# One weight buffer for a whole fp32 three-block program, with loads begun by the stage before

**Profiler page.** How to read it: one execution, slowest core, us unless ns; L and a number is a source line. 1 busy time by engine, 2 the same in 40 slices (tenths; PEclk the granted TensorE clock), 3 DMA queues, 4 the chain that set the end, 5 groups by cost and what they waited for, 6 DMA issues and landing times. The chain is left out here.

```text
span 3961.2 us, 41731 instructions
## 1 busy us (share of the span) xinstructions
PE 3140.9 (79%) x15811; PEld 2183.8 (55%) x15811; DVE 1129.2 (29%) x1919; ACT 866.2 (22%) x1623; POOL 708.1 (18%) x729
## 2 busy tenths in 40 slices
PE   6577886987778799988879767888849986788884
PEld 5366663956666687867856553333328864333331
DVE  3431552240112212333638440000034444100002
ACT  2401652113221332011431211111121142111112
POOL 0200440003331342000024011111112332111111
PEclk9888897998889899989966878898869998888887
DMA  3023110203322332222100248999942203799995
GB/s 99 19 65 87 46 39 9 82 1 85 85 75 64 85 97 88 85 85 75 54 1 1 75 172 325 402 398 400 396 169 86 75 1 123 319 397 394 398 403 214
DMA packets 249231, 601.49 MB, mean 152 GB/s; under 512 B 39221, under 2 KB 203571, under 8 KB 224412
## 3 DMA queue, kind: packets, MB, share of 16 engines
q1 hardware_dynamic: 238236, 583.12, 40.5%
q0 software_dynamic: 10880, 16.83, 1.3%
HBM read 594.58 MB, written 24.16 MB: 156 GB/s over the span
## 5 line engine op out<-in xcount | busy, mean ns | idle before, releaser
L2242 PE MATMUL bank<-moe_raw,ex_xT 128*64 128x512 f32 x2048 | 555.5, 704 | 154.2 <-DMA moe_raw<-in_moe_w_up 152.0
L223 PE MATMUL bank<-hT_hi,cut_hi 128*128 128x512 f32 x1248 | 502.3, 402 | 149.0 <-POOL cut_lo L1503 77.2
L223 PE MATMUL bank<-hT_lo,cut_hi 128*128 128x512 f32 x1248 | 497.5, 399 | 0.0
L223 PE MATMUL bank<-hT_hi,cut_lo 128*128 128x512 f32 x1248 | 496.7, 398 | 0.0
L2242 PEld LDWEIGHTS bank<-moe_raw,ex_xT 128*64 128x64 f32 x2048 | 187.5, 162 | 474.7 <-issue 470.8
L223 PEld LDWEIGHTS bank<-hT_hi,cut_hi 128*128 128x128 f32 x1248 | 240.2, 193 | 206.8 <-POOL cut_lo L1503 78.7
L2329 DVE TENSOR_TENSOR ex_h<-ex_gate,bank 64x512 f32<-64x512 f32 x64 | 44.1, 690 | 992.9 <-ACT ex_gate L2292 992.9
L1503 POOL TENSOR_TENSOR cut_lo<-raw,cut_hi 128x2048 fp32r<-128x2048 f32 x46 | 211.1, 4590 | 611.1 <-ACT cut_hi L1522 611.1
L256 DVE CAST cut_hi<-raw 128x2048 fp32r<-128x2048 f32 (+1 forms) x118 | 118.0, 1000 | 618.5 <-PE bank L223 488.2
L223 PEld LDWEIGHTS bank<-hT_lo,cut_hi 128*128 128x128 f32 x1248 | 240.2, 192 | 54.5 <-issue 1.4
L223 PEld LDWEIGHTS bank<-hT_hi,cut_lo 128*128 128x128 f32 x1248 | 239.8, 192 | 53.9
(11 more groups left out here) (488 smaller groups left out, 4672.8 us busy)
## 6 DMA issues: line engine op xcount, KB each, us to landing
moe_raw<-in_moe_w_gate SPq DMA_DIRECT2D x64, 2048.0 KB, 13.8
moe_raw<-in_moe_w_up SPq DMA_DIRECT2D x64, 2048.0 KB, 18.3
moe_raw<-in_moe_w_down SPq DMA_DIRECT2D x64, 2048.0 KB, 9.3
raw<-in_w_in SPq DMA_DIRECT2D x26, 1024.0 KB, 5.4
raw<-in_w_ffn_in SPq DMA_DIRECT2D x44, 512.0 KB, 4.9
raw<-in_ssd_w_in SPq DMA_DIRECT2D x20, 1024.0 KB, 5.4
raw<-in_attn_w_qkv SPq DMA_DIRECT2D x18, 1024.0 KB, 5.0
raw<-in_w_in SPq DMA_DIRECT2D x24, 512.0 KB, 4.4
```

The costliest lines, as they stand in the source:

```text
L223: last = nc.tensor.matmul(out, a(pa, k), b(pb, k), start=(k == 0 and n == 0), stop=(k == total - 1 and n == len(TERMS) - 1))
L2242: last = nc.tensor.matmul(GU[s][rows, :], xT[:, s, k * ER:(k + 1) * ER], raw[:, s, which, k * HID:(k + 1) * HID], start=(k == 0), stop=(k ...
```

**Starting point.**

- median of 3 runs: 3959.74 us (3959.22 to 3969.52)
- profiled execution: 3963.14 us, span 3961.2 us, mean granted TensorE clock 0.867
- TensorE matmul busy: 3140.9 us, 79% of the span
- VectorE, ScalarE, GpSimd busy: 1129.2, 866.2, 708.1 us
- DMA: 601.49 MB, mean 152 GB/s

**Reference program.**

```python
def hybrid_layer(x, ...):
    h = rms_norm(x, norm_g[0])
    proj = h @ w_in
    (lru_x, lru_g, nsa_q, nsa_kv, nsa_gate, gla_q, gla_k, gla_v, gla_og, gla_lr,
     merge_logit) = jnp.split(proj, cuts, axis=-1)
    ...
    gates = jax.nn.sigmoid(merge_logit.reshape(B_, S_, N_BRANCH, D_))
    merged = (gates[:, :, 0] * (y_a @ w_branch[0])
              + gates[:, :, 1] * (y_b @ w_branch[1])
              + gates[:, :, 2] * (y_c @ w_branch[2]))
    x = x + rms_norm(merged @ w_out, norm_g[1])
    h = rms_norm(x, norm_g[2])
    gt, up = jnp.split(h @ w_ffn_in, 2, axis=-1)
    x = x + rms_norm((jax.nn.silu(gt) * up) @ w_ffn_out, norm_g[3])
```

**Patch.** One tensor `raw` of 16 KB a partition is kept for the whole program, with a view for each kind of stage. A list of openings holds the first loads of each projection in order; the stage before issues them once its own last weights have been read, and their semaphores live on into the stage that waits for them. Three buffers of the scans are moved into `raw`, and the next opening is then issued when the scan is through. The branch splits, and that of the merged sum, run beside products inside the stage that uses them. In `gated` the subtraction for `lo` moves from GpSimd to VectorE. In `project_model` the last three rows of weights are walked row tile by row tile, so tile t of the result ends before t+1 begins. In the tails GpSimd's additions move to VectorE, and in the layer norm the scaling and the bias become one VectorE instruction.

```diff
     for sem in RESTING:
         nc.release_semaphore(sem)
+    sems = [*sems, *also]
     for sem in sems:
         nc.gpsimd.sem_clear(sem)
     RESTING[:] = sems
+
+
+class Opening:
+
+
+    def __init__(self, nc, loads):
+        self.loads, self.loaded = loads, [nc.alloc_semaphore(f"opening_{nc.next_id()}") for _ in loads]
+
+    def begin(self, sp):
+        for load, loaded in zip(self.loads, self.loaded):
+            load(sp, loaded)
+
+
+def next_opening(nc, K):
+
+    now = K.opening
+    loads = next(K.openings, None)
+    K.opening = loads and Opening(nc, loads)
+    return now, K.opening
+
+
+def opening_columns(K, w, *columns):
+    return [lambda sp, sem, s=s, at=at: sp.dma_start(K.raw_columns[:, s], w[:, :, at:at + CW]).then_inc(sem, 16) for s, at in enumerate(columns)]
+
+
+def opening_rows(K, w):
+    return [lambda sp, sem, s=s: sp.dma_start(K.raw_rows[:, s, :], w[s * P:(s + 1) * P, :]).then_inc(sem, 16) for s in range(3)]
+
+
+def opening_gated(K, load):
+    return [lambda sp, sem, s=s: load(sp, K.raw_gated[:, s], s, sem) for s in range(2)]
+
+
+def all_openings(K, A):
+
+    w_in = A.w_in[0].rearrange("(k p) m -> p k m", p=P)
+    w_ssd = A.ssd_w_in_2[0].rearrange("(k p) m -> p k m", p=P)
+    yield opening_columns(K, w_in, C_LRU_X, C_LRU_G)
+    yield opening_columns(K, w_in, C_KV, C_KV + CW)
+    yield [lambda sp, sem, s=s: load_heads(w_in, 0, s)(sp, K.raw_columns[:, s], 0, sem) for s in range(2)]
+    yield opening_columns(K, w_in, C_GLA_Q, C_GLA_Q + CW)
+    yield opening_columns(K, w_in, C_GLA_V, C_GLA_V + CW)
+    for b in range(3):
+        yield opening_gated(K, load_branch(A, b))
+    yield opening_rows(K, A.w_out[0])
+    yield opening_gated(K, load_ffn(A))
+    yield opening_rows(K, A.w_ffn_out[0])
+    yield opening_columns(K, w_ssd, SI, SI + CW)
+    yield opening_columns(K, w_ssd, 0, CW)
+    yield opening_rows(K, A.ssd_w_out_2[0])
+    yield opening_columns(K, A.attn_w_qkv_2[0].rearrange("(k p) m -> p k m", p=P), 0, CW)
+    yield opening_rows(K, A.attn_w_o_2[0])
...
@@ -347,22 +385,33 @@
         return i * total + (credit + sum(tiles[:c]) - tiles[c - 1])
+    now, then = next_opening(nc, K)
+    raw, w_loaded = K.raw_columns, now.loaded
     with ExitStack() as mem:
-        raw = mem.enter_context(nc.sbuf_tensor(f"raw_{nc.next_id()}", [P, 2, kt, CW], F32))
         cut = Pair(mem, nc, f"cut_{nc.next_id()}", [P, 2, kt, CW])
-        with stage(nc, "w_loaded0", "w_loaded1", "w_rounded", "w_split", "products", "read_out", *beside.names) as (
-                block, (w0, w1, w_rounded, w_split, products, read_out, *beside.sems)):
-            w_loaded = [w0, w1]
+        with stage(nc, "w_rounded", "w_split", "products", "read_out", *beside.names, also=w_loaded) as (
+                block, (w_rounded, w_split, products, read_out, *beside.sems)):
             @block.sync
             def _(sp):
                 def run(c, job, i):
                     sp.wait_ge(w_split, i * n + c + 1)
                     job.load(sp, raw[:, c % 2], i, w_loaded[c % 2])
-                    if c == 1:
-                        beside.loads(sp)
-
-                sweep(sp, run)
+
+                beside.loads(sp)
+                for c in range(2, n):
+                    run(c, (lead or jobs)[c], 0)
+                if lead:
+                    with sp.Fori(1, 1 + passes) as i:
+                        for c, job in enumerate(jobs):
+                            run(c, job, i)
+                elif passes > 1:
+                    with sp.Fori(1, passes) as i:
+                        for c, job in enumerate(jobs):
+                            run(c, job, i)
+                if begin:
+                    sp.wait_ge(w_split, n * (first + passes) + 2)
+                    then.begin(sp)
             @block.vector
             def _(dve):
...
@@ -431,22 +480,25 @@
     on_pool = None
...
+def project_model(nc, K, w, kt, x, tail, fresh=None):
     SLOTS = 3
     with ExitStack() as mem:
-        raw = mem.enter_context(nc.sbuf_tensor(f"raw_{nc.next_id()}", [P, SLOTS, D], F32))
+        now, then = next_opening(nc, K)
+        raw, w_loaded = K.raw_rows, now.loaded
         cut = Pair(mem, nc, f"cut_{nc.next_id()}", [P, SLOTS, D])
-        with stage(nc, *[f"w_loaded{s}" for s in range(SLOTS)], "w_rounded", "w_split", "products", "done", *tail.names) as (block, sems):
-            w_loaded, (w_rounded, w_split, products, done, *tail.sems) = sems[:SLOTS], sems[SLOTS:]
+        with stage(nc, "w_rounded", "w_split", "x_rounded", "x_split", "products", "done", *tail.names, also=w_loaded) as (
+                block, (w_rounded, w_split, x_rounded, x_split, products, done, *tail.sems)):
             @block.sync
             def _(sp):
-                for k in range(kt):
-                    if k >= SLOTS:
-                        sp.wait_ge(w_split, k - SLOTS + 1)
+                for k in range(SLOTS, kt):
+                    sp.wait_ge(w_split, k - SLOTS + 1)
                     sp.dma_start(raw[:, k % SLOTS, :], w[k * P:(k + 1) * P, :]).then_inc(w_loaded[k % SLOTS], 16)
                 tail.loads(sp)
+                if then:
+                    sp.wait_ge(w_split, kt)
+                    then.begin(sp)
             @block.vector
             def _(dve):
...
@@ -456,24 +508,42 @@
                     if k >= SLOTS:
                         dve.wait_ge(products, k - SLOTS + 1)
                     split_weights(nc, dve, raw[:, s, :], cut.hi[:, s, :], cut.lo[:, s, :], w_rounded, k + 1).then_inc(w_split, 1)
+                    if fresh is not None:
+                        dve.wait_ge(x_rounded, k + 1)
+                        nc.vector.tensor_tensor(x.lo[:, k, :], fresh[:, k, :], x.hi[:, k, :].bitcast(F32), ALU.subtract).then_inc(x_split, 1)
                 tail.vector(dve, done)
             @block.tensor
...
-                for k in range(kt):
+                def add(t, half, k):
+                    return product(nc, K.bank[2 * t + half], lambda part, k: part_of(x, part)[:, k, t * P:(t + 1) * P],
+                                   lambda part, k: part_of(cut, part)[:, k % SLOTS, half * 512:(half + 1) * 512], 1, k, kt)
+
+                def ready(k):
                     pe.wait_ge(w_split, k + 1)
+                    if fresh is not None:
+                        pe.wait_ge(x_split, k + 1)
+
+                for k in range(kt - SLOTS):
+                    ready(k)
                     for t in range(TT):
                         for half in range(2):
-                            last = product(nc, K.bank[2 * t + half], lambda part, k: part_of(x, part)[:, k, t * P:(t + 1) * P],
-                                           lambda part, k: part_of(cut, part)[:, k % SLOTS, half * 512:(half + 1) * 512], 1, k, kt)
+                            last = add(t, half, k)
+                    last.then_inc(products, 1)
+                for t in range(TT):
+                    for k in range(kt - SLOTS, kt):
+                        if t == 0:
+                            ready(k)
+                        for half in range(2):
+                            last = add(t, half, k)
                             if k == kt - 1:
                                 last.then_inc(done, 1)
-                    if k < kt - 1:
-                        last.then_inc(products, 1)
                 tail.tensor(pe)
             @block.scalar
             def _(act):
+                for k in range(0 if fresh is None else kt):
+                    nc.scalar.activation(x.hi[:, k, :], fresh[:, k, :], ACT.Copy).then_inc(x_rounded, 1)
                 tail.scalar(act, done)
             if tail.on_pool:
...
                 nc.vector.scalar_tensor_tensor(out=self.term[:, t, :], in0=self.product(t), scalar=stat[:, 0, 0, t:t + 1], in1=self.g[:, :],
                                                op0=ALU.mult, op1=ALU.mult).then_inc(scaled, 1)
+                dve.wait_ge(scaled, t + 1)
+                nc.vector.tensor_tensor(K.x[:, t, :], K.x[:, t, :], self.term[:, t, :], ALU.add).then_inc(added, 1)
             if self.g_next is not None and 1 <= step <= TT:
                 t = step - 1
                 dve.wait_ge(squared2, t + 1)
...
+            if step >= 3 and isinstance(self.dst, Pair):
+                t = step - 3
                 dve.wait_ge(rounded, t + 1)
                 hi, lo = tile_columns(self.dst.hi, t, self.sort), tile_columns(self.dst.lo, t, self.sort)
                 for k in range(KD if self.sort else 1):
@@ -651,9 +723,9 @@
         return tile.rearrange("p k (j r) -> p k r j", r=TT) if self.sort else tile
...
-            if 1 <= step <= TT:
-                t = step - 1
-                act.wait_ge(inverted, t + 1)
-                act.wait_ge(shifted, t + 1)
-                nc.scalar.activation(K.x[:, t, :], K.x[:, t, :], ACT.Copy, scale=self.rstd[:, t:t + 1]).then_inc(scaled, 1)
-            if step >= 3 and step - 3 < TT and self.dst is not None:
-                t = step - 3
```

(159 more changed lines are left out.)

7 lines of the change are left out of this document (3 added, 4 removed).

**Estimate beforehand.** TensorE was taken to bound the kernel inside stages and to idle between them; merge 54 and 8 us, openings 90 and FFN 2 us, ends 22 us sum to 176 us, discounted to 148 us: 3812 us, between 3770 and 3860.

**After the run.** Faster: a run takes 3.6% less time than it did.

The changed kernel takes 3822.22 us (median of 4 runs, 3821.00 to 3828.23) against 3961.82 us of the kernel before, measured with it. The ratio is 0.9639, with a 95% interval of 0.9623 to 0.9655: 139.6 us less.

A forecast was written before the change was run, and what follows sets the result against it.

The forecast's parts named there:

- Gain only between stages, none in the loops: Steady loops: only 4 of GpSimd's 46 subtractions were waited for, so the split is hidden there and no gain was expected.
- strongest way to a slower end: Gated loops: VectorE delays bank release by 2.29 us in each of 46 tiles; 4065 us if openings give nothing; slower 0.03.
- Merge: Three branches: stand-alone split goes, leaving a barrier, 1.92 us rounding and 2.29 us subtraction; 18 us less each, 54 us.
- Split ahead of the output projection: Before the output projection: the stand-alone split goes too, about 8 us less.
- Openings: Start of each projection: the wait for its first load, about 6 us with issue, goes; some 15 give 90 us.
- GpSimd's subtraction replaced by VectorE's: Weight split: VectorE's subtraction takes 2.29 us, GpSimd's 4.60 us; within the merge term in branches, 2 us at the FFN.
- Ends: Five ends: row tiles finishing one after another and additions on VectorE take 4 to 5 us from each, about 22 us.
- The discount of a sixth: Whole sum: 176 us cut to 148 us, since some idle time belongs to barriers and predecessors.
- Experts unchanged: Mixture-of-experts stretches: they stay as they were.

**Why the prediction was right in the total, and which steps missed.**

The main cause: the kernel got 139.6 us faster above all because TensorE waits less at stage boundaries for weights to land. With only the loads put back into their own stages the changed kernel took 3902.7 us, 80.5 us more, and TensorE's waits for split weights grew by 79.2 us, nearly the same amount. The other parts are worth less, each undone alone: the splits of the branches and of the merged sum beside products 26.2 us, the ends tile by tile 36.4 us, the subtraction on VectorE instead of GpSimd 15.9 us. The four add up to 159.0 us, more than the 139.6 us of the whole: two of them depend on each other, and one stage got 10.4 us slower (both below).

The forecast was 3812 us with a range of 3770 to 3860; it measured 3822.2 us. The mechanism held: waits between stages went, and the loops stayed as they were. That the total came within some 10 us is in part luck, since several terms missed in opposite directions. Step by step:

- **Gain only between stages, none in the loops: right.** TensorE's busy time is 3140.9 us before and 3143.1 us after. The first branch takes 76.2 and 76.1 us from its first to its last combined tile. So the strongest way to a slower end, VectorE delaying the release of banks in 46 tiles, did not happen: its 2.29 us per tile lie in idle time.
- **Merge, forecast 18 us for each of three branches, 54 us: too large.** The traces show 15.0, 14.1 and 13.8 us, 42.9 us. The step that failed took VectorE's idle time from 888.6 us on as the stage's own, with weights ready to be split from about 892 us on. But the stage ahead, which transposes the branch's output, was not over: ScalarE's last copies of it end at 895.80 us in the kernel before, and the first product follows 19.5 us later.

```profile
892.62 3.18 ACT L190 ACTIVATE y<-bank,vec 128x512 f32<-128x512 f32 x5 [0.17 <-PE bank L181]
...
915.31 0.80 PE L223 MATMUL bank<-hT_hi,cut_hi 128*128 128x512 f32 x1 [20.66 <-POOL cut_lo L1503]
```

  After the change it is 4.8 us (877.23 to 882.01 us). The idle time of one engine doesn't tell where a stage begins; TensorE's own wait comes close: 20.66 us before, 6.08 us after, 14.6 us.
- **Split ahead of the output projection, forecast 8 us: too large.** The traces show 16.1 us up to the first statistics of that tail, but 8.2 us of it go with the old order of products and 2.2 us with the load put back into its stage. With only the splits put back into stages of their own that point comes 4.4 us later.
- **Openings (first loads begun by the stage before), forecast 15 at 6 us, 90 us: too large.** There are sixteen; putting all of them back into their own stages costs 80.5 us, about 20 us of it in the three branches, whose loads the merge term already held: at least two of the fifteen were counted twice. The other thirteen are worth some 57 us of the 77.0 us between the traces of this run and of the changed kernel, 4.4 us each, less than the landing of 5.0 us alone. Nor is there one price: by TensorE's single waits in these two traces the four openings of output projections are worth 3.6 to 4.8 us each, the first of the linear attention 0.8 us, the others 4.9 to 6.7 us.
- **GpSimd's subtraction replaced by VectorE's, forecast 2.3 us in each branch within the merge term, and 2 us at the FFN: too small in the branches.** With only the subtraction back on GpSimd the kernel took 15.9 us more: by the traces 5.2, 3.9 and 5.5 us in the branches, 1.0 us at the FFN. With the branch split now on VectorE beside it, a subtraction on GpSimd blocks that split: eight instructions took 13.31 us instead of 4.90 us, and TensorE waited 5.3 us more for the branch's low parts. The Trainium skill, "SBUF — State Buffer", section "Who interferes with whom", says that a VectorE instruction with two SBUF inputs contends with a GpSimd instruction that reads SBUF, and that the ports these two engines share are an exclusive lock. The trace agrees, with 0.68 us that became up to 5.07 us beside subtractions of 4.5 to 5.2 us. In the kernel before, the split stage was over when GpSimd began (901.66 and 910.8 us in the first branch), so the two never met: the split beside products pays in full only with the subtraction on VectorE.
- **Ends, forecast 4 to 5 us at each of five, 22 us: too small.** With the ends as before the kernel took 36.4 us more, with only the order of products as before 21.0 us more. The forecast went by TensorE's wait of 58.6 us for x ahead of its transposes, and that is still 49.5 us after the change. What it hardly priced is the overlap: in the output projection, with the last three weight rows walked tile by tile, the first tile's statistics begin 12.2 us ahead of the last product instead of 3.8 us.
- **Not foreseen: a loss of 10.4 us in the scan of the linear attention.** Its instructions are the same, but TensorE's granted clock stayed lower for longer (last section).
- **The discount of a sixth.** The terms' 176 us were cut to 148 us (an exact sixth leaves 147 us) for idle time that belongs to barriers and predecessors. The merge and the openings held more of that than the 28 us, about 44 us between them; the ends, 14 us above their term, made up for part of it.
- **Experts unchanged: right.** From the router's logits to the first scaled row of the outcome the first layer's experts take 567.6 us before and 568.5 us after.

What stays open is the scan's slow clock. The scan took 88.2 to 88.3 us in six profiles: two of the changed kernel and those with the loads, the splits, the subtraction or the order of products as before. It was shorter in the kernel before (77.6 us) and with the ends as before (80.3 us), where the program up to the end of the scan is that of the changed kernel. No run here tells what sets it.

**What to carry to other kernels.**

Price a stage boundary by the bottleneck engine's own wait before its first instruction, and take from it only what runs one after another there: landing, rounding, subtraction, barrier. Count each boundary in one term only. Loads that need nothing from the stage before belong at its end; here that alone was worth 80.5 us of 139.6 us. Before putting two elementwise jobs side by side on VectorE and GpSimd, see whether both read two operands from SBUF: here they ran one after the other, and a split that was hidden beside products made TensorE wait.

**What the runs showed of the hardware that was not expected.**

A VectorE subtraction of two SBUF tiles, 0.68 us alone, took up to 5.07 us beside one of 4.5 to 5.2 us on GpSimd. The kernel before shows the same in its tails: scaling a 128x1024 tile by a row on VectorE took 1.28 us alone and up to 2.98 us while GpSimd's addition of 2.34 us ran.

The same matmuls ran at two clocks. In the scan of the linear attention the granted clock fell to 0.50 in both kernels, the lower of its two levels (1.2 GHz), after TensorE had worked through a projection at 1.00 and then waited about 2 us for VectorE's mask. Before the change it was low for about 7 us, after the change for about 31 us of the same scan; with the ends as before it was 14 us. Eight matmuls on the tile gla_keT that take 1.99 us at 1.00 took 3.78 us at 0.50. The stretches of the kernel before, and then after (window, its us, busy time and instructions by engine, granted clock, DMA share, GB/s):

```profile
795.00:820.00 25.00, 20.51 (x82) 13.00 (x83) 8.85 (x20) 5.50 (x4) 0.00 (x0) 0.86 0.01 3
820.00:840.00 20.00, 19.49 (x92) 12.22 (x91) 9.36 (x22) 2.66 (x10) 0.00 (x0) 1.00 0.00 1
```

```profile
767.00:801.00 34.00, 30.13 (x77) 17.02 (x78) 8.30 (x19) 5.20 (x3) 0.00 (x0) 0.56 0.01 2
801.00:821.00 20.00, 19.65 (x90) 12.67 (x91) 9.09 (x20) 2.52 (x9) 0.00 (x0) 0.97 0.00 1
```

About the same work (82 and 77 matmuls) took 25 us at a mean clock of 0.86 and 34 us at 0.56.
